# A decoder step on one core: how the five weight slots of the mixing part are divided

## The chip, the cores and the metric

The kernel runs on one core of a Trainium2 chip. A core has TensorE (matrix products; loading its weights is shown as a lane of its own, PEld), VectorE (DVE), ScalarE (ACT), GpSimd (POOL) and SyncE (SP), which here does nothing but issue transfers. Each engine works through its own instructions in order and meets the others at semaphores. The metric is the device time of one execution in microseconds; lower is better.

## The reference, cut to what matters

One step of a decoder of two layers, for a prompt of 256 tokens and 8 samples of one token each: 264 columns in all, with a width of 1024. In each layer the middle part is the mixing part, with a feed-forward part on either side:

```python
def decoder_layer(x, c, ...):
    mod = (silu(c) @ w_ada + b_ada)              # adaLN: 9 vectors of 1024 a sequence
    x = sub_out(x, swiglu(sub_in(x, 0), ffn_up[0], ffn_down[0]), 0, 0.5)
    h = sub_in(x, 1)
    pa, pb, pg = split_cols(h @ w_in, ...)       # the projection
    ya = rwkv7_branch(pa, ...)                   # 16 heads of 64
    yb = gdn_branch(pb, ...)                     # 8 heads of 128
    g_a, g_b = split(sigmoid(pg), 2)
    merged = (g_a * ya + g_b * yb) @ w_out
    x = sub_out(x, merged, 1, 1.0)
    x = sub_out(x, swiglu(sub_in(x, 2), ffn_up[1], ffn_down[1]), 2, 0.5)
```

All inputs and outputs are float32. `w_ada`, the weights of the adaLN vectors, depends only on the conditioning `c`, so its products can be taken anywhere ahead of their use.

## The kernel before

All weights come through one buffer, `ring`: five slots of 128 x 1024 float32, 512 KB each. The plan (`weight_plan`) is one list of tiles in the order of their use. `ring_slots` gives each tile the slot, of those open to its kind, whose last user comes earliest in the plan, and remembers that user as `before[n]`. SyncE sorts all loads by `before[n]` and issues them in that order (L760, in `load`), each behind a wait on the semaphore `lin_done` until TensorE has ended the product of that user. In the feed-forward parts every kind may use all five slots. In the mixing part an adaLN block may use slot 4 alone, a tile of the projection (`in`, `ab`, `zg`) slots 0 to 3.

A tile of the projection goes through three engines. ScalarE casts it into one of three buffers `w_hi` (`high`, L639), as soon as it is loaded and the product three tiles before has ended. VectorE subtracts the cast part and leaves the rest in the slot (`low`, L647). TensorE then takes 24 products of 128 x 128 with 264 columns (`linear`; every matmul is made by the helper at L776): cast weight by cast input, cast weight by rest of the input, rest of the weight by cast input. ScalarE and VectorE do this two tiles ahead: where they come to the tile of a turn, their code first casts (or subtracts) the tile of two turns later, and only then takes the result of the turn's own product:

```python
ahead(act, high, (l, kind, i))
act.wait_ge(lin_done.sem, done((l, kind, i)))
...
act.activation(pa[:, i, :], src, ACT.Copy, scale=ncol[...])
```

An adaLN block (a unit of 256 x 512) is not split: TensorE reads the slot itself in 4 small matmuls (8 rows of the trace: a product in plain float32 shows as two), once the load is in (`ada_piece`, group `bank<-ring,c`).

The mixing part is a loop over 91 turns, written out by hand for each engine. In turns 0 to 51, 54 to 61 and 67 to 82 TensorE begins with one projection tile (`dense`), and other work of the turn follows; the last in a turn is an adaLN piece (`mix_pieces`): one in each turn up to 89 in layer 0, one in every second turn up to 78 in layer 1. Four of five pieces read a block; the fifth sums up.

Turns 5 to 29 are the preparation stretch of the RWKV branch: `prep(j, s)` for eight pairs of heads j, each three turns after the last. I name the three turns of a group by what follows the projection on TensorE. In turn B (s = 1) it is one matmul of the sum of squares. In turn C (s = 2) TensorE has nothing more; there VectorE works out the operands of the pair, the eight operations up to `ops_ready`, and ahead of these it takes the shift of that turn's projection (helper L1733) and the subtraction for the tile two turns on. In turn A (s = 3) TensorE, behind the projection, waits for `ops_ready` and takes the products of the pair, 41 small matmuls (82 rows), the first with `ones_half`. The operations of VectorE in these turns are recorded at the helpers L1730 and L1733.

Turns 30 to 51 are the inversion stretch (`invert`, matmuls at L553, L561 and L566, VectorE at L591 and L600), beside the projection tiles of the other branch. From turn 79 the samples' own steps are in the loop.

Of the kernel before, what the change touches and what calls it, by code (L numbers as in the profile page):

```python
# [43 lines left out]
RING = 5  # L44
# [125 lines left out]
def ring_slots(plan, in_mixing):  # L170

    ended, count = [-1] * RING, [0] * RING
    slot, before, nth_load = [], [], []
    for n, (_, kind, _) in enumerate(plan):
        own = range(RING)
        if n in in_mixing:
            own = (RING - 1,) if kind == "ada" else range(RING - 1)
        s = min(own, key=lambda s: ended[s])
        slot.append(s)
        before.append(ended[s])  # L180
        ended[s] = n
        count[s] += 1
        nth_load.append(count[s])
    return slot, before, nth_load
# [5 lines left out]
def build(nc, I, O):  # L190
    ctx = ExitStack()
    with ctx:
# [417 lines left out]
        xs_rows = part(big, WORK + 2176, P)  # L610
        plan, in_mixing = weight_plan()
        slot, before, nth_load = ring_slots(plan, in_mixing)
        where = {key: n for n, key in enumerate(plan)}
        splits = [key for key in plan if key[1] != "ada"]
# [1664 lines left out]
```

## Time and profile before

| | |
|---|---|
| median of 3 runs | 2522.92 us (2517.0 to 2530.67) |
| the profiled execution | 2525.17 us |
| its span in the profile | 2523.4 us |
| granted TensorE clock, mean | 0.903 |
| TensorE busy | 2264.7 us (90%) |
| VectorE busy | 1302.0 us (52%) |
| ScalarE busy | 927.0 us (37%) |
| preparation stretch, as read below | layer 0 from 296 to 480 us, layer 1 from 1536 to 1720 us |
| later turns of layer 0, as read below | from 580 to 740 and from 740 to 870 us |

The profile is of one execution. Its page shows busy times by engine, forty slices of the span, the chain of work that ended last, and the costliest groups of instructions; the trace behind it can be asked for the waits of an engine, for a timeline, or for busy times in given windows. In a row, `bank<-ring,c` is what an instruction writes and reads, in the program's names, and in brackets stand the idle time of the engine just ahead of it and what ended it. `SPq` is a transfer's issue on SyncE's queue; `x2` in a timeline joins two like instructions, with the time from the first one's start to the last one's end. The granted clock (PEclk) is 1.00 at 2.4 GHz and 0.50 at 1.2 GHz.

### The profile page before, as it was taken

To read this page: it belongs to the slowest core of one execution; us is meant where nothing else is said; L and a number is where in the kernel's file an instruction comes from. 1 tells how busy PE (TensorE), PEld (TensorE's weight loads), DVE (VectorE), ACT (ScalarE), POOL (GpSimd) and SP (SyncE) were. 2 spreads that over 40 slices of the span, in tenths; PEclk is the share of its full clock that TensorE was granted. 3 is DMA by queue.
4 is the path that set the end of the run, shared out by engine and by line. 5 is a ranking of instruction groups with operands and counts; after the bars stand their busy time and mean duration, and the time that the engine had idled before them with its cause. 6 is when DMAs were issued, how large, how long until landed. Compare 5 with 4: busy or idle time off the path is not lost.

```text
span 2523.4 us, 54714 instructions
## 1 busy us (share of the span) xinstructions
PE 2264.7 (90%) x24188; PEld 2035.3 (81%) x24188; DVE 1302.0 (52%) x2045; ACT 927.0 (37%) x1740; POOL 7.3 (0%) x38
## 2 busy tenths in 40 slices
PE   5999699999999997699969996999999989968997
PEld 3899578898878875589969995889988788657997
DVE  3554445554345424478556644555543652256863
ACT  2334353433455201333434344334435521042333
POOL 1000000000000000000000000000000000000000
PEclk7999899999999576799989998899989976778998
DMA  6777365554454412367636663434434331334863
GB/s 224 230 221 216 102 173 160 145 152 125 132 141 128 110 40 59 92 198 232 188 94 179 181 176 110 117 110 125 113 99 114 101 77 31 79 92 134 241 193 102
DMA packets 551995, 349.29 MB, mean 138 GB/s; under 512 B 17620, under 2 KB 512566, under 8 KB 550206
## 3 DMA queue, kind: packets, MB, share of 16 engines
q1 hardware_dynamic: 489344, 302.23, 41.9%
q10 hardware_dynamic: 62414, 43.55, 6.6%
q8 instruction: 191, 3.13, 0.5%
q14 instruction: 46, 0.38, 0.1%
HBM read 329.91 MB, written 16.14 MB: 137 GB/s over the span
## 4 chain that ended last, share of the span: by engine, by line
PE 76%; DVE 11%; ACT 4%; DMA 4%; issue 3%; ACTq 1%; SPq 0%; DVEq 0%
PE bank L776 67%; DMA ring<-in_w_ada 3%; PE bank L566 3%; PE bank L553 3%; PE bank L561 3%; DVE big L1730 1%; DVE h L1730 1%; DVE far L1730 1%; DVE y L1730 1%; DVE h_r L1730 1%; DVE ring_r L647 1%; DVE xT L1733 1%; ACT w_hi_r L639 1%; DVE h L1781 1%; DVE y L1733 1%
## 5 line engine op out<-in xcount | busy, mean ns | idle before, releaser
L776 PE MATMUL bank<-big_r,w_hi_r 128*128 128x264 f32 x4160 | 1074.7, 293 | 85.4 <-DVE h_r L1730 75.3
L776 PE MATMUL bank<-big_r,ring_r 128*128 128x264 f32 (+1 forms) x3456 | 993.7, 288 | 0.0
L776 PEld LDWEIGHTS bank<-big_r,w_hi_r 128*128 128x128 f32 x4160 | 747.9, 191 | 153.5 <-DVE h_r L1730 78.9
L776 PE MATMUL bank<-h_r,w_hi_r 128*128 128x264 f32 x2752 | 796.8, 290 | 0.0
L647 DVE TENSOR_TENSOR ring_r<-ring,w_hi_r 128x1024 fp32r<-128x1024 f32 (+2 forms) x440 | 524.1, 1195 | 463.9 <-ACT w_hi_r L639 460.4
L776 PEld LDWEIGHTS bank<-big_r,ring_r 128*128 128x128 f32 (+1 forms) x3456 | 662.5, 192 | 1.0
L639 ACT CAST w_hi_r<-ring 128x1024 fp32r<-128x1024 f32 (+2 forms) x440 | 451.8, 1027 | 544.9 <-PE bank L776 371.3
L776 PEld LDWEIGHTS bank<-h_r,w_hi_r 128*128 128x128 f32 x2752 | 529.8, 193 | 1.3
L776 PE MATMUL bank<-big,far 64*64 64x64 f32 (+2 forms) x1440 | 153.7, 263 | 0.0
L1730 DVE TENSOR_TENSOR big<-big,bank 128x264 f32<-128x264 f32 (+4 forms) x146 | 66.8, 464 | 116.8 <-PE bank L776 96.9
L776 PEld LDWEIGHTS bank<-big,far 64*64 64x64 f32 (+1 forms) x1440 | 121.1, 142 | 7.2 <-issue 6.9
L776 PE MATMUL bank<-ring,c 128*32 128x256 f32 x1152 | 97.4, 418 | 26.1 <-DMA ring<-in_w_ada 22.7
L776 PE MATMUL bank<-big 128*64 128x64 f32 (+4 forms) x704 | 96.2, 292 | 12.7 <-DVE big L1730 11.0
L553 PEld LDWEIGHTS bank<-far 64*64 64x64 f32 x2304 | 82.3, 154 | 20.3 <-DVE far L600 11.8
L553 PE MATMUL bank<-far 64*64 64x32 f32 x2304 | 86.5, 236 | 12.7 <-DVE far L600 8.5
L776 PE MATMUL bank<-far 64*64 64x64 f32 (+2 forms) x928 | 95.9, 268 | 0.1
L776 PEld LDWEIGHTS bank<-big 128*64 128x64 f32 (+2 forms) x704 | 67.2, 174 | 35.5 <-DVE big L1730 15.6
L566 PE MATMUL bank<-far 64*64 64x32 f32 x2304 | 88.6, 238 | 2.5 <-issue 1.9
L776 PE MATMUL bank<-h,mean_all 128*128 128x264 f32 x160 | 48.2, 466 | 46.4 <-ACT h L1301 46.4
L566 PEld LDWEIGHTS bank<-far 64*64 64x64 f32 x2304 | 85.3, 158 | 4.7 <-DVE far L591 2.3
L776 PEld LDWEIGHTS bank<-far 64*64 64x64 f32 (+2 forms) x928 | 71.5, 157 | 13.7 <-issue 9.1
L776 PEld LDWEIGHTS bank<-h,mean_all 128*128 128x128 f32 x160 | 36.8, 236 | 56.7 <-ACT h L1301 49.0
(283 smaller groups left out, 2185.9 us busy)
## 6 DMA issues: line engine op xcount, KB each, us to landing
ring<-in_ffn_up SPq DMA_DIRECT2D x176, 512.0 KB, 4.3
ring<-in_w_in SPq DMA_DIRECT2D x148, 512.0 KB, 3.8
ring<-in_w_ada SPq DMA_DIRECT2D x144, 512.0 KB, 3.9
ring<-in_ffn_down SPq DMA_DIRECT2D x64, 512.0 KB, 3.8
far<-in_state_gdn_ssm ACTq DMA_DIRECT2D x28, 512.0 KB, 5.1
ring<-in_ffn_down SPq DMA_DIRECT2D x32, 384.0 KB, 3.3
ring<-in_w_out SPq DMA_DIRECT2D x16, 512.0 KB, 3.8
out_sample_gdn_ssm<-far ACTq DMA_DIRECT2D x16, 512.0 KB, 4.2
```

Of the source, the lines that this page charges most:

```text
L553: i = pe.matmul(banks[2][hf, u * 32:(u + 1) * 32].rearrange("p (a t) -> p a t", t=1 << n), lt[hf, u, :], unit_cols(t_b[hf, u, :], n, 0), s ...
L561: i = pe.matmul(banks[4][hf, u * 32:(u + 1) * 32].rearrange("p (a t) -> p a t", t=1 << n), tt_b[hf, u, :], unit_cols(x_b[hf, u, :], n, 0), ...
L566: i = pe.matmul(banks[3][hf, u * 32:(u + 1) * 32].rearrange("p (a t) -> p a t", t=1 << n), x_b[hf, u, :], unit_cols(tt_b[hf, u, :], n, 1), ...
L639: act.copy(w_hi[:, m % HI, 0:size], ring[:, slot[n], 0:size]).then_inc(hi_ready.sem, hi_ready.one())
L647: dve.tensor_tensor(ring_r[:, slot[n], 0:size], w, w_hi[:, m % HI, 0:size].bitcast(F32), ALU.subtract).then_inc(lo_ready.sem, lo_ready.one())
L776: return pe.matmul(out, lhsT, rhs, start=start, stop=stop)
L1730: return dve.tensor_tensor(out, a, b, op)
L1733: return dve.scalar_tensor_tensor(out, a, s, b, op0, op1)
L1781: dve.tensor_scalar(h[:, j, 0:NPR], h[:, j, 0:NPR], mod_a[:, NT * s + j, 0:1], modv[:, 3 * NT * s + j, 0:1], ALU.mult, ALU.add)
```

## The change

Inside the mixing part adaLN blocks may use slots 3 and 4, and the projection's tiles slots 0 to 2.

```diff
--- before.py
+++ after.py
@@ -174,7 +174,7 @@
     for n, (_, kind, _) in enumerate(plan):
         own = range(RING)
         if n in in_mixing:
-            own = (RING - 1,) if kind == "ada" else range(RING - 1)
+            own = (RING - 2, RING - 1) if kind == "ada" else range(RING - 2)
         s = min(own, key=lambda s: ended[s])
         slot.append(s)
         before.append(ended[s])
```

The instructions of TensorE, VectorE, ScalarE and GpSimd stay as they are, in kind and order. What changes is the user whose end releases a load, and so the order in which SyncE issues loads. On SyncE where layer 0's first feed-forward part ends (`in_ffn_down` are its last tiles, `in_w_in` the projection's, `in_w_ada` adaLN blocks, `lin_done` the end of a product), before:

```order
L760 DMA ring<-in_ffn_down 128x8x128 [waits lin_done] x2
L760 DMA ring<-in_ffn_down 128x6x128 [waits lin_done]
L760 DMA ring<-in_w_in 128x8x128 [waits lin_done]
L760 DMA ring<-in_w_ada 128x2x512 [waits lin_done]
L760 DMA ring<-in_w_in 128x8x128 [waits lin_done] x2
L768 DMA big<-in_rwkv_w 64x1024 [waits lin_done]
```

On SyncE at the same place in the changed kernel:

```order
L760 DMA ring<-in_ffn_down 128x8x128 [waits lin_done] x2
L760 DMA ring<-in_ffn_down 128x6x128 [waits lin_done]
L760 DMA ring<-in_w_ada 128x2x512 [waits lin_done] x2
L760 DMA ring<-in_w_in 128x8x128 [waits lin_done] x2
L768 DMA big<-in_rwkv_w 64x1024 [waits lin_done]
```

The first two projection tiles stand behind two adaLN blocks now, where the first stood ahead of the only one, and the third is no longer among the loads ahead of `in_rwkv_w`.

On SyncE at the start of layer 1's mixing part, behind the two transfers of `in_rwkv_w` and `in_rwkv_a`, before:

```order
L768 DMA big<-in_rwkv_a 64x1024
L760 DMA ring<-in_w_in 128x8x128 [waits lin_done] x2
L760 DMA ring<-in_w_ada 128x2x512 [waits lin_done]
L760 DMA ring<-in_w_in 128x8x128 [waits lin_done] x2
L760 DMA ring<-in_w_ada 128x2x512 [waits lin_done]
```

On SyncE at the same place in the changed kernel:

```order
L768 DMA big<-in_rwkv_a 64x1024
L760 DMA ring<-in_w_ada 128x2x512 [waits lin_done]
L760 DMA ring<-in_w_in 128x8x128 [waits lin_done]
L760 DMA ring<-in_w_ada 128x2x512 [waits lin_done]
L760 DMA ring<-in_w_in 128x8x128 [waits lin_done] x2
L760 DMA ring<-in_w_ada 128x2x512 [waits lin_done]
```

Each adaLN block stands one projection tile earlier or more, since a block is released by the block two before it, and a projection tile by the tile three before it.

## Rows read from the trace of the kernel before

**Rows 1.** parts 4 and 5 of the page: chain by line; one costliest group

```profile
PE bank L776 67%; DMA ring<-in_w_ada 3%; PE bank L566 3%; PE bank L553 3%; PE bank L561 3%; DVE big L1730 1%; DVE h L1730 1%; DVE far L1730 1%; DVE y L1730 1%; DVE h_r L1730 1%; DVE ring_r L647 1%; DVE xT L1733 1%; ACT w_hi_r L639 1%; DVE h L1781 1%; DVE y L1733 1%
...
L776 PE MATMUL bank<-ring,c 128*32 128x256 f32 x1152 | 97.4, 418 | 26.1 <-DMA ring<-in_w_ada 22.7
```

**Rows 2.** waits of TensorE, four stretches: us in total, times, longest us

```profile
PE bank L776 <- DMA ring<-in_w_ada: 9.6, 11, 1.5
...
PE bank L776 <- DMA ring<-in_w_ada: 4.4, 4, 2.3
...
PE bank L776 <- DMA ring<-in_w_ada: 4.7, 2, 4.4
...
PE bank L776 <- DVE big L1730: 9.7, 8, 3.0
```

**Rows 3.** timeline of one group in layer 1, 1666 to 1676 us

```profile
1666.83 3.71 SPq L760 DMA_DIRECT2D ring<-in_w_in  x2
...
1668.80 1.05 ACT L639 CAST w_hi_r<-ring 128x1024 fp32r<-128x1024 f32 x1
...
1669.88 1.23 DVE L647 TENSOR_TENSOR ring_r<-ring,w_hi_r 128x1024 fp32r<-128x1024 f32 x1 [1.99 <-ACT w_hi_r L639]
...
1670.17 0.48 ACT L1382 ACTIVATE big<-bank,ncol 128x264 f32<-128x264 f32 x1 [0.32 <-PE bank L776]
...
1671.03 0.48 DVE L1733 SCALAR_TENSOR_TENSOR big<-bank,pcol,big 128x255 f32<-128x255 f32 x1
...
1674.60 0.70 PE L776 MATMUL bank<-far,ones_half 128*128 128x256 f32 x2 [0.79 <-DVE big L1730]
```

**Rows 4.** windows: the end of the mixing part, layer 0 and layer 1

```profile
821.22:877.72 56.50, 50.56 (x935) 44.92 (x935) 30.39 (x32) 10.83 (x19) 0.00 (x0) 0.58 0.40 105
2045.04:2096.03 50.99, 41.30 (x878) 39.87 (x878) 30.30 (x32) 9.37 (x15) 0.00 (x0) 0.60 0.23 54
```

**Rows 5.** part 6 of the page: DMA issues

```profile
ring<-in_w_in SPq DMA_DIRECT2D x148, 512.0 KB, 3.8
```

**Rows 6.** windows: products and the next projection, four groups; one inversion stretch

```profile
1582.29:1597.77 15.48, 15.48 (x111) 15.03 (x112) 5.39 (x10) 2.46 (x6) 0.00 (x0) 0.57 0.01 3
1605.57:1614.56 8.99, 8.99 (x107) 8.59 (x108) 4.79 (x8) 2.27 (x5) 0.00 (x0) 1.00 0.25 73
1622.87:1632.42 9.55, 9.55 (x115) 8.74 (x116) 5.23 (x8) 2.27 (x5) 0.00 (x0) 1.00 0.39 108
1691.90:1706.10 14.20, 14.20 (x115) 12.94 (x116) 5.11 (x8) 2.63 (x6) 0.00 (x0) 0.64 0.26 74
1860.79:1874.50 13.71, 13.71 (x162) 12.53 (x162) 8.79 (x19) 3.18 (x6) 0.00 (x0) 0.50 0.14 41
```

**Rows 7.** timeline of TensorE: first row of products, with idle time ahead

```profile
364.45 0.70 PE L776 MATMUL bank<-far,ones_half 128*128 128x256 f32 x2 [0.57 <-DVE big L1730]
...
456.12 0.70 PE L776 MATMUL bank<-far,ones_half 128*128 128x256 f32 x2 [0.57 <-DVE big L1730]
...
1582.29 0.70 PE L776 MATMUL bank<-far,ones_half 128*128 128x256 f32 x2 [3.00 <-DVE big L1730]
...
1605.57 0.70 PE L776 MATMUL bank<-far,ones_half 128*128 128x256 f32 x2 [0.59 <-DVE big L1730]
...
1691.90 0.70 PE L776 MATMUL bank<-far,ones_half 128*128 128x256 f32 x2 [1.28 <-DVE big L1730]
...
1860.79 0.50 PE L553 MATMUL bank<-far 64*64 64x32 f32 x5 [2.55 <-DVE far L600]
```

**Rows 8.** timelines of SyncE's queue and of ScalarE, 262 to 275 us

```profile
263.89 0.37 SPq L760 DMA_DIRECT2D ring<-in_w_ada  x1
266.80 3.27 SPq L760 DMA_DIRECT2D ring<-in_w_in  x2
...
270.56 1.05 ACT L639 CAST w_hi_r<-ring 128x1024 fp32r<-128x1024 f32 x1 [2.65 <-DMA ring<-in_w_in]
271.89 0.38 ACT L1332 COPY y<-bank 128x264 f32<-128x264 f32 x1 [0.29 <-PE bank L776]
```


## The prediction

> **What bounds the kernel now.** I read the page's chain first, then TensorE's waits stretch by stretch, then the timeline of one group of turns. The reader is to see three things.
>
> TensorE's matmul line L776 alone makes up 67% of the chain that ended last; the adaLN blocks' loads are on that chain with 3% [rows 1]. So what counts is what stops TensorE, and how fast it is clocked.
>
> In layer 0's mixing part TensorE waits for adaLN loads: 9.6 us in the preparation stretch, 4.4 and 4.7 us in the two later stretches [rows 2]. In layer 1, with an adaLN piece only every second turn, the preparation stretch has no such wait; TensorE waits there for VectorE, 9.7 us in 8 times [rows 2]. The 18.7 us of layer 0 are all that the second adaLN slot can remove directly, 0.7% of the span.
>
> The third thing is the chain inside the preparation stretch. Its turns come in threes: B (projection, then one small matmul), C (projection, then VectorE's long step alone), A (projection, then TensorE's products, which need what VectorE made in C). One such chain in layer 1, from the end of projection B [rows 3]: SP issues the load that this end releases (of the tile four later) at 1666.83; ScalarE casts the tile of the next B at 1668.80; VectorE subtracts at 1669.88; ScalarE evicts C at 1670.17; VectorE's step runs from 1671.03; TensorE starts the products at 1674.60, after 0.79 us idle. So B's end to the products takes 7.8 us, of which 5.8 us lie between the start of the cast and the products, with hardly a pause; TensorE itself was ready after 7.0 us.
>
> **The change part by part.** Nothing moves on TensorE, ScalarE or VectorE; SP's loads get other slots, so other releases.
>
> *The adaLN side.* A block's load is now released by the piece two before it, not by the last one. A full turn then covers it. What goes: in the first turns of layer 0, 2.8 us (two waits of the stretch's 9.6; the rest of the 9.6 lies inside the groups of three, and there VectorE's step is late next, so I count it with the periods below); later 4.4 and 4.7 us. What is late next there is TensorE's own work in the first; in the last, VectorE's sample steps: layer 0 needs 56.50 us from the last projection to the next stage and layer 1, without adaLN pieces, 50.99 [rows 4], so the gain there lies between 0 and 5.5 us and I take the 4.7. Gain: 2.8 + 4.4 + 4.7 = 11.9 us.
>
> *The projection side.* With four slots a projection's load is released by the tile four before it, with three by the tile three before. For the tile of the next B, which ScalarE casts in turn C, that is B itself. ScalarE works in order: behind that cast stand the eviction of C and all of A; VectorE's subtraction waits for the cast, and behind it stand the shift of C and the long step. A load of a projection tile takes 3.8 us (median) from issue to landing [rows 5]. So the cast can start 3.8 us after B's end, where it started 2.0 us after it (1668.80 against 1666.83), and the products start 3.8 + 5.8 = 9.6 us after B's end, where it was 7.8. The casts of turn B have long pauses ahead of them (the products lie between), and those of turn A delay an eviction that nothing waits for before VectorE's step is over: nothing for both.
>
> Per period, from products to products: the products with the next projection B take 9.0 us without an adaLN piece and 9.55 with one [rows 6]. New period in layer 1: 9.6 + 9.3 = 18.9, against (1674.60 - 1605.57)/4 = 17.26 [rows 3, 7]; 1.6 us in each of 7 periods, 11.2 us. In layer 0: 9.6 + 9.55 = 19.15, against (456.12 - 364.45)/5 = 18.33 [rows 7]; 0.8 us in 7 periods, 5.7 us. The very first group of each layer is later by its own table load and isn't touched. Should the load be hidden after all, the term is zero, and in layer 0 negative (below).
>
> In the inversion stretch, turns 30 to 51, the same lateness exists, but there TensorE's own inversion steps stand between two projections and cover it; I count nothing. If that cover failed as it does in the preparation stretch, 1.6 us in three turns, the 22 turns would pay 12 us a layer. Below nothing it can't go: there is no wait for adaLN loads in these turns to win back but what the later 4.4 us hold.
>
> *The start of layer 0's mixing part.* SP now issues two adaLN loads ahead of the first two projection tiles, so the second of these tiles goes when the second of the pair of 266.80 now goes, at 266.80 + 3.27 - 0.37 = 269.7 (0.37 us is one issue), and not at 266.8 [rows 8]. With the 3.8 us it lands at 273.5, and with 1.05 us its cast ends at 274.6. Behind the cast on ScalarE stands the eviction of the FFN's last output tile, which began at 271.89. The whole chain to the next normalisation is behind that: 2.7 us lost.
>
> *The clock.* This is the largest term and the least certain. TensorE will stand idle before the products for 9.6 - 7.0 = 2.6 us in layer 1. In layer 0 one more adaLN piece lies in these turns, 97.4 us / 144 = 0.7 us each [rows 1], so 1.9 us. The trace shows what such an idle time does: after 3.00 us ahead of the products at 1582.29 the granted clock over products and projection was 0.57, and they took 15.48 us, not 9.0; after 2.55 us at 1860.79 it was 0.50 (that is 1.2 GHz, not 2.4) for 13.7 us. After 1.28 us at 1691.90 it fell to 0.64, and 14.20 us stand against 9.55; after 0.59 us at 1605.57 it stayed at 1.00 [rows 6, 7]. One fall costs 15.48 - 8.99 = 6.5 or 14.20 - 9.55 = 4.7 us; I take 5.5. In layer 1 six of the seven groups are new to it (one is slow already): 6 x 5.5 = 33 us. In layer 0, with about 1.9 us, I count half of seven: 3.5 x 5.5 = 19.2 us. The bounds are 0 and 13 x 6.5 = 84.5 us.
>
> Sum: -11.9 + 11.2 + 5.7 + 2.7 + 33 + 19.2 = 59.9 us. The profiled execution took 2525.17 us (span 2523.4, 1.8 us around it), 0.1% above the median of 2522.92; on that median it gives 2583 us.
>
> The row of adaLN waits has a rule on its side. The Trainium skill (Trainium Kernel Development and Optimization, Best Practices) says to double-buffer so that transfers overlap with compute; by it alone the second adaLN slot is right, and the result is the rival of the faster kernel, below. The rule counts the buffer that is added and not the one that is taken; the rows weigh both.
>
> **The rivals.**
>
> Faster: the projection loads stay hidden. Then the adaLN gain is whole: 11.9 us, and in layer 0 the periods fall to what those without an adaLN wait take, 8.0 (7.8 and the piece that layer 0 has more, part of it hidden) + 9.55 = 17.6, 0.75 us in each of 7; less the 2.7 us of the start: -14.4 us, 2508.5 us. For it: TensorE has waits in layer 0 that surely go. Against it: it needs the load to land within 2.0 us of its issue, and the median is 3.8 [rows 5].
>
> Slower, but without falls of the clock: 11.2 + 5.7 + 2.7 - 11.9 = +7.7 us, 2530.6 us. For it: the smaller of the two long idle times above is 2.55 us; layer 1's 2.6 us lie hardly beyond it, and layer 0's 1.9 us below. Against it: 1.28 us were enough once.
>
> Slower, with a fall in every group: 7.7 + 84.5 = +92 us, 2615 us. It decides itself in layer 0: if 1.9 us are enough there, as 1.28 us were once, this is the case. For it speaks that the products don't bring the clock back soon: at 1582.29 and 1691.90 the time over products and projection grew by half [rows 6]. Against it: 3.5 falls more than I count in layer 0 would have to come from idle times that no row shows.
>
> That the change does not do what it says: SP's order shows two adaLN loads ahead of the first projection tiles, so the two slots are in use from the start; I give it no chance of its own.
>
> **How the numbers follow.** Forecast (falls in most groups of layer 1, some of layer 0): 0.62, its own range 2555 to 2608. No falls: 0.18. Falls everywhere: 0.12. Faster: 0.08. The range of 8 in 10 has to take in the case without falls, and reaches from 2528 to 2608. A measurement of this kernel can tell about 0.5%, 12.6 us, from no change. Faster by more than that: 0.08. Slower: the forecast, the case with all falls, and 0.04 of the case without (a few falls are enough): 0.78. Within: the remaining 0.14.
>
> **What would show it.** The adaLN waits of TensorE in layer 0 should be under 3 us in all. In the preparation stretch ScalarE's cast in turn C should be ended by a DMA of a projection tile, 3.8 us after B's end, and TensorE's idle time before the products, put down to VectorE, should be 1.7 to 2.9 us. The periods should be 19 us where the clock stays and 24 to 25 us where it falls, and the granted clock of the stretch in layer 1 well under 1.00. The first FFN's last eviction in layer 0 should stand 2.7 us later after its matmul. The forecast is wrong if projection loads land within 2 us, if the idle time stays under 1.3 us, or if idle times of 2.6 us leave the clock at 1.00.

## The result, and the profile after

The changed kernel takes 2594.14 us in the median (2586.79 to 2596.98, four runs), the kernel before 2519.96 us on the same chip: a ratio of 1.0284, 95% interval 1.0242 to 1.0325, so 74.2 us slower, where 59.9 were forecast. The profiled execution of it took 2596.98 us (span 2595.2, against 2523.4), and the times below are its own.

The group of the adaLN pieces (part 5 of the page after):

```profile
L776 PE MATMUL bank<-ring,c 128*32 128x256 f32 x1152 | 100.2, 424 | 7.4 <-DMA ring<-in_w_ada 4.5
```

Against [rows 1] TensorE's idle time ahead of adaLN pieces fell from 26.1 to 7.4 us. So the change did what it says. The waits of TensorE after (us in total, times, longest), in the preparation stretch of layer 0 (296 to 520 us) and of layer 1 (1520 to 1810 us):

```profile
PE bank L776 <- DVE big L1730: 17.0, 8, 2.9
...
PE bank L776 <- DVE big L1730: 21.7, 8, 3.3
```

No wait for an adaLN load is left there. In its place stands a wait for VectorE: 17.0 us in layer 0, where before 3.1 us of it stood beside the 9.6 us for adaLN loads of [rows 2], and 21.7 us in layer 1, where it was 9.7. One group of layer 1 shows how it comes (timeline after, from the end of projection B; the group answers to [rows 3]):

```profile
1657.44 0.37 SPq L760 DMA_DIRECT2D ring<-in_w_in  x1
...
1661.34 1.05 ACT L639 CAST w_hi_r<-ring 128x1024 fp32r<-128x1024 f32 x1 [1.83 <-DMA ring<-in_w_in]
...
1662.30 0.48 ACT L1382 ACTIVATE big<-bank,ncol 128x264 f32<-128x264 f32 x1
...
1662.42 1.23 DVE L647 TENSOR_TENSOR ring_r<-ring,w_hi_r 128x1024 fp32r<-128x1024 f32 x1 [3.91 <-ACT w_hi_r L639]
...
1663.56 0.48 DVE L1733 SCALAR_TENSOR_TENSOR big<-bank,pcol,big 128x255 f32<-128x255 f32 x1
...
1667.14 0.80 PE L776 MATMUL bank<-far,ones_half 128*128 128x256 f32 x1 [2.70 <-DVE big L1730]
```

The load is issued at B's end, 1657.44. ScalarE's cast begins 3.9 us later, and the row says what ended its pause: a projection load. Behind it stand the eviction (L1382) and the subtraction (L647), then VectorE's shift (L1733) and long step, and at last the products, 9.7 us after B's end, with TensorE idle for 2.70 us. Before, the same stations were 2.0 and 7.8 us after B's end, with 0.79 us idle.

What such an idle time did to the clock, first in TensorE's timeline (the first row of the products of four groups), then in windows from there to the end of the next projection. A window's row gives its stretch and length, the busy time and number of instructions of TensorE, of its weight loads, of VectorE, ScalarE and GpSimd, and at its end the granted clock, the DMA share and GB/s:

```profile
373.84 0.48 PE L776 MATMUL bank<-far,ones_half 128*128 128x256 f32 x1 [2.15 <-DVE big L1730]
...
393.00 0.63 PE L776 MATMUL bank<-far,ones_half 128*128 128x256 f32 x1 [1.83 <-DVE big L1730]
...
1642.20 0.55 PE L776 MATMUL bank<-far,ones_half 128*128 128x256 f32 x1 [2.51 <-DVE big L1730]
...
1769.77 0.48 PE L776 MATMUL bank<-far,ones_half 128*128 128x256 f32 x1 [2.59 <-DVE big L1730]
```

```profile
373.84:383.39 9.55, 9.55 (x115) 8.74 (x116) 5.24 (x8) 2.27 (x5) 0.00 (x0) 1.00 0.31 91
393.00:410.06 17.06, 17.06 (x111) 16.30 (x112) 5.24 (x8) 2.53 (x8) 0.00 (x0) 0.51 0.08 25
1642.20:1657.41 15.21, 15.21 (x107) 14.48 (x108) 5.24 (x8) 2.26 (x5) 0.00 (x0) 0.55 0.08 22
1769.77:1779.32 9.55, 9.55 (x115) 8.74 (x116) 4.96 (x8) 3.10 (x9) 0.00 (x0) 1.00 0.25 72
```

This work takes 9.55 us at full clock (8.99 us without an adaLN piece, [rows 6]), and 14 to 17 us where the clock was half for most of it. Of the eight groups of layer 0 six ran slow so, where none did before; of layer 1 seven, where two did before (at 1582.29 and 1691.90). Not every idle time of this length was followed by a fall: 2.15 us at 373.84 and 2.59 us at 1769.77 were not, 1.83 us at 393.00 was. The Trainium skill (TensorE: Matmul & The Clock Gate, HAM oscillation — how this bites in real kernels) describes a kernel that waits for a load in every tile and begins every tile at half clock; these rows show a pattern like it in 13 of the 16 groups, though it is VectorE that TensorE waits for, with the load two engines further back.

The whole preparation stretch in windows, from the end of turn 8's projection to the end of turn 30's, layer 0 and then layer 1, before and after:

```profile
345.72:484.16 138.44, 129.19 (x1355) 114.95 (x1354) 76.40 (x140) 57.54 (x143) 0.00 (x0) 1.00 0.52 150
1579.30:1722.42 143.12, 133.42 (x1274) 123.30 (x1274) 77.56 (x145) 55.76 (x139) 0.00 (x0) 0.92 0.39 112
```

```profile
345.71:526.52 180.81, 163.86 (x1355) 146.42 (x1354) 77.23 (x145) 57.61 (x144) 0.00 (x0) 0.79 0.39 116
1613.70:1803.77 190.07, 168.34 (x1277) 156.16 (x1278) 77.84 (x146) 58.07 (x141) 0.00 (x0) 0.73 0.29 84
```

So 42.4 us were lost in layer 0's stretch and 47.0 in layer 1's, 89.3 in all, with the granted clock down from 1.00 to 0.79 and from 0.92 to 0.73. Outside these stretches the profiled execution gained 17.5 us: 8.1 us in layer 0 between turn 30 and the output projection and 9.5 us behind turn 30 in layer 1. The rest cancels: the first turns of layer 0's mixing part gained 3.7 us, their start lost 1.2, and 2.5 us were already lost at 212 us, ahead of everything that the change moves.

### The profile page after: what moved, and what is told of

Read it like the earlier page. It is cut to its first block, busy times and chain, and to the rows that moved or that the text cites. A ratio compares the mean times of both kernels' runs of the same rounds, so it can differ in the third digit from the quotient of the medians.

```text
span 2595.2 us, 54714 instructions
## 1 busy us (share of the span) xinstructions
PE 2325.6 (90%) x24188; PEld 2092.6 (81%) x24188; DVE 1301.6 (50%) x2045; ACT 927.3 (36%) x1740; POOL 7.4 (0%) x38
## 4 chain that ended last, share of the span: by engine, by line
PE 76%; DVE 11%; ACT 4%; DMA 4%; issue 4%; ACTq 1%; SPq 0%; DVEq 0%
PE bank L776 67%; PE bank L566 3%; PE bank L553 3%; DMA ring<-in_w_in 3%; PE bank L561 2%; DVE far L1730 1%; DVE big L1730 1%; ACT w_hi_r L639 1%; DVE h L1730 1%; DVE ring_r L647 1%; DVE h_r L1730 1%; DVE y L1730 1%; DVE xT L1733 1%; DVE h L1781 1%; DVE far L1733 1%
## 5 line engine op out<-in xcount | busy, mean ns | idle before, releaser
L647 DVE TENSOR_TENSOR ring_r<-ring,w_hi_r 128x1024 fp32r<-128x1024 f32 (+2 forms) x440 | 524.1, 1195 | 526.5 <-ACT w_hi_r L639 523.0
L776 PEld LDWEIGHTS bank<-h_r,w_hi_r 128*128 128x128 f32 x2752 | 536.8, 195 | 1.2
L776 PE MATMUL bank<-big,far 64*64 64x64 f32 (+2 forms) x1440 | 195.0, 297 | 0.0
L776 PEld LDWEIGHTS bank<-big,far 64*64 64x64 f32 (+1 forms) x1440 | 146.0, 160 | 9.2 <-issue 8.7
L553 PEld LDWEIGHTS bank<-far 64*64 64x64 f32 x2304 | 81.1, 152 | 19.2 <-DVE far L600 11.5
L566 PE MATMUL bank<-far 64*64 64x32 f32 x2304 | 87.4, 236 | 2.4 <-issue 1.9
```

Source lines behind the costliest of these rows:

```text
L553: i = pe.matmul(banks[2][hf, u * 32:(u + 1) * 32].rearrange("p (a t) -> p a t", t=1 << n), lt[hf, u, :], unit_cols(t_b[hf, u, :], n, 0), s ...
L566: i = pe.matmul(banks[3][hf, u * 32:(u + 1) * 32].rearrange("p (a t) -> p a t", t=1 << n), x_b[hf, u, :], unit_cols(tt_b[hf, u, :], n, 1), ...
L647: dve.tensor_tensor(ring_r[:, slot[n], 0:size], w, w_hi[:, m % HI, 0:size].bitcast(F32), ALU.subtract).then_inc(lo_ready.sem, lo_ready.one())
L776: return pe.matmul(out, lhsT, rhs, start=start, stop=stop)
```

## The experiments

The theory: a projection tile's load, now released by the tile three before, lands late; the cast and the subtraction that wait for it stand ahead of VectorE's step; the step is late, TensorE stands idle, and its clock falls. Rivals: the adaLN loads, issued earlier, do the harm; the clock falls for a reason of its own; the late load holds TensorE by itself.

**The lost slot alone.** The projection keeps three slots, the adaLN blocks have one, the fifth is used by no tile of the mixing part.

```diff
-            own = (RING - 2, RING - 1) if kind == "ada" else range(RING - 2)
+            own = (RING - 1,) if kind == "ada" else range(RING - 2)
```

> adaLN blocks have slot 4 alone again, the projection keeps slots 0 to 2, slot 3 stands idle in the mixing part. Theory (the projection's lost slot is the whole loss): the preparation stretch of layer 1 stays as in the changed kernel (products 9.7 to 9.9 us behind turn B's matmul, idle time ahead of them 2.5 to 2.9 us, six or seven falls of the clock), and layer 0 pays its adaLN waits again (12 to 19 us) beside falls: 2590 to 2615 us. Rival (the adaLN loads, issued earlier, crowd the projection's loads in SyncE's queue or on the DMA engines): with one adaLN slot the loss goes, 2520 to 2540 us.

Measured: 2587.43 us, ratio 1.0266 (1.0225 to 1.0307). The preparation stretches (windows, layer 0 and layer 1), and in layer 0 TensorE's waits from 296 to 520 us and the first row of one group's products:

```profile
349.93:507.04 157.11, 142.26 (x1354) 126.62 (x1354) 76.26 (x142) 57.12 (x144) 0.00 (x0) 0.91 0.46 132
1599.86:1781.06 181.20, 158.97 (x1274) 147.05 (x1274) 77.94 (x146) 56.15 (x140) 0.00 (x0) 0.77 0.31 88
```

```profile
PE bank L776 <- DMA ring<-in_w_ada: 10.8, 9, 2.3
...
PE bank L776 <- DVE big L1730: 8.7, 7, 2.2
```

```profile
396.14 0.48 PE L776 MATMUL bank<-far,ones_half 128*128 128x256 f32 x1 [0.28 <-DVE big L1730]
```

In layer 1 most of the loss stays with one adaLN slot (181.20 us, against 143.12 before and 190.07 with the change): the adaLN loads are not its cause. Nor do they delay the casts of layer 0: from its second group on these begin 3.9 to 4.1 us behind turn B's matmul here, and 4.0 to 4.7 us behind it in the changed kernel. Layer 0 gave something that neither theory said. With the adaLN waits back it is faster than the changed kernel, 157.11 against 180.81 us, and only two of eight groups ran slow. TensorE waits for the adaLN load in turn C (1.58 us at 392.11) and so reaches the products later: 0.28 us are left to wait at 396.14. The expected 2590 us and more were therefore somewhat too high. The wait that the change removes had filled the time that TensorE now spends idle ahead of the products.

**The idle time filled.** The changed kernel, with eight matmuls on constants ahead of the wait, into a part of PSUM that nothing reads.

```diff
+FILL = 8
...
                         if s == 3:
+                            pe.wait_ge(kkrs.sem, kkrs.at(j + 1))
+                            for _ in range(FILL):
+                                mm(banks[6][:, 384:512], ones_half[:, :], ident[:, :])
                             pe.wait_ge(ops_ready.sem, ops_ready.at(j + 1))
```

> The changed kernel with eight small matmuls (128x128, into a part of PSUM that nothing reads) on TensorE in turn A, between the projection and the wait for VectorE's operands; results are the same. They take about 2.6 us by the 128x256 rows, the length of the idle time. Theory (the idle time lets the clock fall, and the falls are about 63 of the 74 us): the granted clock stays at 1.00 over the products, turns from products to the next turn B take 9.4 us and not 14 to 17, the periods are 19 to 20 us; 2594 - 11 falls x 6 us = 2528 us, between 2520 and 2545. Rival (the clock falls for another reason, as the load on the chip, and the idle time only stands beside it): the falls stay, 2585 to 2605 us.

Measured: 2530.98 us, ratio 1.0046 (1.003 to 1.0061). The preparation stretches (windows), and TensorE's timeline in one group and the first row of another:

```profile
351.36:498.67 147.31, 143.75 (x1482) 129.37 (x1481) 77.10 (x144) 57.59 (x144) 0.00 (x0) 1.00 0.48 142
1585.73:1737.54 151.81, 143.01 (x1403) 133.37 (x1401) 77.95 (x147) 56.17 (x140) 0.00 (x0) 0.96 0.37 105
```

```profile
1608.95 0.48 PE L777 MATMUL bank<-far,ones_half 128*128 128x256 f32 x1 [1.47 <-DVE big L1734]
...
1650.24 1.95 PE L777 MATMUL bank<-ident,ones_half 128*128 128x128 f32 x16
...
1653.09 0.70 PE L777 MATMUL bank<-far,ones_half 128*128 128x256 f32 x2 [0.90 <-DVE big L1734]
```

Work that does nothing made the changed kernel 63 us faster. The operands come as late as without it (B's matmul at 1643.23, products 9.86 us later); only the clock differs, 1.00 and 0.96 in place of 0.79 and 0.73. It fell in one group, behind 1.47 us of idle time at 1608.95. Against the kernel before 8.9 and 8.7 us are left. In layer 0, where no group falls here or before, this is what the late operands cost by themselves, less the adaLN waits that went. In layer 1 one group falls here (15.2 us in place of 9.0) where two did before (15.5 and 14.2 in place of 9.4 and 9.6), so there the late operands cost some 4.5 us more than the 8.7, by an estimate from these times. The rest of the loss is the clock.

**The step made late in another way.** The kernel before, slots and loads as they were, and VectorE takes the first operation of its long step four times more.

```diff
+                            for _ in range(4):
+                                settle(stt(kkn, k, k_k[:, j:j + 1], rs_t, ALU.mult, ALU.mult))
                             stt(kkn, k, k_k[:, j:j + 1], rs_t, ALU.mult, ALU.mult)
```

> The kernel before, slots and loads untouched; only VectorE's long step in turn C is made longer by its first operation taken four times more (256 columns, some 0.45 us each by the rows of that step: about 1.8 us, with the same result). Theory (what costs is that VectorE's operands come late, whatever makes them late): idle time ahead of the products about 2.6 us in layer 1, the clock falls there in most groups, 7 x 1.8 + 6 falls x 6.5 = 52 us in layer 1; in layer 0, where adaLN waits make TensorE late too, 5 to 35 us: 2565 to 2605 us in all, idle times ended by VectorE and none by a projection load. Rival (the load and its slot matter by themselves): 14 x 1.8 us at most, 2530 to 2545 us with the clock at 1.00.

Measured: 2608.72 us, ratio 1.0351 (1.0328 to 1.0375), somewhat above the expected range. The five operations in VectorE's timeline, the first row of the products of two groups, and the preparation stretches:

```profile
1666.50 2.56 DVE L1733 SCALAR_TENSOR_TENSOR far<-big,pcol,far 128x256 f32<-128x256 f32 x5
```

```profile
402.97 0.48 PE L776 MATMUL bank<-far,ones_half 128*128 128x256 f32 x1 [0.95 <-DVE big L1730]
...
1646.17 0.64 PE L776 MATMUL bank<-far,ones_half 128*128 128x256 f32 x1 [2.87 <-DVE big L1730]
```

```profile
348.07:520.54 172.47, 151.63 (x1354) 134.63 (x1354) 91.43 (x173) 57.49 (x143) 0.00 (x0) 0.86 0.42 120
1614.01:1808.11 194.10, 167.54 (x1276) 155.52 (x1278) 93.23 (x177) 57.17 (x140) 0.00 (x0) 0.75 0.29 82
```

The five operations take 2.56 us where one takes 0.48, so the step is 2.1 us later (1.8 were expected). That alone, with every slot and load as before, costs more than the change did (87.4 us against 74.2), and the clock falls in all eight groups of layer 1. In layer 0 adaLN waits took up part of the delay again (0.95 us idle at 402.97, no fall there; four falls in eight groups).

**Cast and subtraction behind the step.** In turn C alone ScalarE evicts first and casts afterwards, and VectorE subtracts behind its long step; once in the changed kernel, once in the kernel before. `long_step(t)` is true in the eight turns C.

```diff
-                        ahead(act, high, (l, kind, i))
+                        if not long_step(t):
+                            ahead(act, high, (l, kind, i))
...
                         o.then_inc(out_taken.sem, out_taken.one())
+                        if long_step(t):
+                            ahead(act, high, (l, kind, i))
...
-                        ahead(dve, low, (l, kind, i))
+                        if not long_step(t):
+                            ahead(dve, low, (l, kind, i))
...
                             prep(j, t - PREP0 - 3 * j)
+                        if long_step(t):
+                            ahead(dve, low, (l, *TILES[tile_of(t)]))
```

> The changed kernel, and in turn C of each group ScalarE evicts first and casts the next turn B's tile behind it; VectorE subtracts behind its long step and not ahead of it. Theory (the late load costs only because the cast and the subtraction stand ahead of the eviction and of VectorE's step): products about 7.5 us behind turn B's matmul, idle time ahead of them at most 0.7 us, no more falls than before, adaLN waits gone: 2500 to 2515 us, faster than both. Rival (the late load holds TensorE by itself, whatever stands where): TensorE waits for the tile in turn B, the loss stays in good part, 2560 to 2595 us.

> The kernel before with the same move of cast and subtraction in turn C. Theory: there the cast delays the step by only some 0.3 us a group (subtraction ends 1671.11, eviction 1670.65), so 14 x 0.3 = 4 us and perhaps one fall of the clock less: 2508 to 2520 us; the adaLN waits of layer 0 stay (15 to 19 us). Rival (the order in turn C is worth as much here as in the changed kernel): 2495 to 2505 us.

Measured: 2501.05 us for the changed kernel with the move, ratio 0.992 (0.9903 to 0.9936), and 2509.4 us for the kernel before with it, ratio 0.996 (0.9945 to 0.9976). One group of the first in its timeline, again from B's end, and its preparation stretches:

```profile
1611.65 3.71 SPq L765 DMA_DIRECT2D ring<-in_w_in  x2
...
1615.00 0.48 ACT L1388 ACTIVATE big<-bank,ncol 128x264 f32<-128x264 f32 x1 [1.28 <-PE bank L781]
...
1615.44 1.05 ACT L644 CAST w_hi_r<-ring 128x1024 fp32r<-128x1024 f32 x1
...
1615.58 0.48 DVE L1741 SCALAR_TENSOR_TENSOR big<-bank,pcol,big 128x255 f32<-128x255 f32 x1 [2.86 <-ACT svx L1389]
...
1619.16 0.70 PE L781 MATMUL bank<-far,ones_half 128*128 128x256 f32 x2 [0.53 <-DVE big L1738]
```

```profile
345.29:479.45 134.16, 129.41 (x1354) 115.08 (x1354) 77.15 (x141) 57.55 (x144) 0.00 (x0) 1.00 0.53 156
1566.10:1695.56 129.46, 122.27 (x1274) 112.94 (x1274) 77.52 (x143) 56.20 (x140) 0.00 (x0) 1.00 0.43 123
```

The load is released as late as in the changed kernel, but nothing that TensorE needs soon stands behind it: the products begin 7.5 us after B's end, with 0.53 us idle, and the clock stays at 1.00 through both stretches. The late load by itself holds nothing. And the second adaLN slot is now worth what was looked for in it: of the two kernels with the move, the one with two adaLN slots is 8.4 us faster (2501.05 against 2509.4; its slowest run took 2502.34, the other's fastest 2508.08). The kernel before with the move keeps its waits for adaLN loads (from 296 to 870 us):

```profile
PE bank L781 <- DMA ring<-in_w_ada: 21.4, 18, 4.7
```

The Trainium skill's rule to double-buffer (Trainium Kernel Development and Optimization, Best Practices) thus pays here once the cast that waits for the late load no longer stands in front of the critical step: the 8.4 us are the second slot's, and the rest of the ratio of 0.992 is the move's own, which brought the kernel before to 0.996.

**The change outside the preparation stretch.** One adaLN slot and four others up to turn 29, two and three from turn 30 on.

```diff
+            ada = 1 if n in prepares else 2
-            own = (RING - 2, RING - 1) if kind == "ada" else range(RING - 2)
+            own = range(RING - ada, RING) if kind == "ada" else range(RING - ada)
```

> One adaLN slot and four for the projection up to turn 29, two and three from then on, so the change without the preparation stretch. Theory (all harm is in the preparation stretch; the later adaLN waits of layer 0, 4.4 and 4.7 us, go): periods as before, the later stretches of layer 0 5 to 10 us shorter: 2509 to 2516 us. Rival (three projection slots cost in the inversion stretch too, or what the adaLN waits give up goes to the next wait): 2518 to 2535 us.

Measured: 2509.64 us, ratio 0.9957 (0.994 to 0.9974). The preparation stretches are those of before:

```profile
349.10:486.91 137.81, 129.19 (x1355) 114.95 (x1354) 76.22 (x140) 57.49 (x143) 0.00 (x0) 1.00 0.53 151
1570.74:1713.88 143.14, 133.41 (x1274) 123.30 (x1274) 77.72 (x145) 55.53 (x139) 0.00 (x0) 0.92 0.39 112
```

But for the 1.2 us at the start of layer 0, all harm lies in the preparation stretch, and three projection slots cost nothing measurable in the inversion stretch.

## Why the prediction was right or wrong, point by point

The direction and the chain that leads to it came out as forecast; the size fell short, 59.9 against 74.2 us (71.8 between the two profiled executions), and the step that failed is the clock term of layer 0, 19.2 us where 34.3 were measured.

- **AdaLN side.** The waits went. Layer 0's first turns, from the end of turn 0's projection to that of turn 8, gained 3.7 us (2.8 forecast), and from turn 30 to the first tile of the output projection 8.1 us (4.4 + 4.7 = 9.1 forecast).
- **Projection side.** The cast was forecast 3.8 us after B's end and the products 9.6; in the group above they stand at 3.9 and 9.7. From turn B's matmul to the products the seven groups of layer 1 lost 11.6 us (11.2 forecast), those of layer 0 6.4 us (5.7 forecast).
- **Start of layer 0.** The eviction of the first feed-forward part's last tile came 2.9 us after the tile's end (274.37), where it had followed at once (2.7 forecast). The stations are those that were named. They stand 2.5 to 2.8 us later than forecast, but 2.5 of these are not the change's: the execution was as late already at its first such eviction (214.34 us, against 211.83 before), ahead of the first load that moved.

```profile
264.23 2.54 SPq L760 DMA_DIRECT2D ring<-in_w_ada  x2
269.31 3.27 SPq L760 DMA_DIRECT2D ring<-in_w_in  x2
...
276.34 1.04 ACT L639 CAST w_hi_r<-ring 128x1024 fp32r<-128x1024 f32 x1 [2.27 <-DMA ring<-in_w_in]
277.29 0.37 ACT L1332 COPY y<-bank 128x264 f32<-128x264 f32 x1
```

  Not all of the 2.9 us reached TensorE. The normalisation's next step on ScalarE had waited 1.42 us for TensorE before (at 275.46) and waits no more; it came 1.5 us late, and the first projection 1.2 us (305.80 against 302.05, less the 2.5). The term of 2.7 us was too large by 1.5.

- **The clock, layer 1.** Forecast: idle times of 2.6 us, six new falls, 33 us. Measured: 2.51 to 2.92 us, falls in six of the seven groups, and 34.9 us more over products and next projection. That the sum fits so well is partly luck. The six falls cost 39.5 us, 6.6 each and not 5.5; the one group that stayed at full clock (1769.77) is the one that was slow before (1691.90), and gave 4.6 us back.
- **The clock, layer 0: the step that missed.** I counted half of seven groups, 19.2 us. Five of the seven fell, at 5.6 us each: 28.1 us. The first group, which I had left out as untouched, fell too: 6.2 us. So 34.3 us. The idle time of 1.9 us was about right as a mean (1.45 to 2.91 us were measured in the seven groups); wrong was to count a fall behind only half of them. In the changed kernel 1.69, 1.83 and 1.89 us were each followed by a fall. And the account of the adaLN waits in these groups was incomplete: I counted them as hidden by the longer period, where the lost-slot experiment shows that they had kept TensorE from standing idle where it hurts. The length of the idle time alone could not give the count, and the trace before showed it: beside the 1.28 us that were followed by a fall (1691.90), these two were not (clock 1.00 over products and projection):

```profile
1622.87 0.48 PE L776 MATMUL bank<-far,ones_half 128*128 128x256 f32 x1 [1.28 <-DVE big L1730]
...
1657.24 0.48 PE L776 MATMUL bank<-far,ones_half 128*128 128x256 f32 x1 [1.33 <-DVE big L1730]
```

  What else decides whether the clock falls was not tried and stays open.
- **What was not in the sum.** Layer 1 behind turn 30 ran 9.5 us shorter. Of these, 6.2 us lie between the last projection's end and the output projection's first tile (191.93 us before), here after, and then in the changed kernel with the late cast, which has the same slots:

```profile
2123.26:2308.96 185.70, 153.09 (x1678) 126.47 (x1679) 77.95 (x131) 27.76 (x51) 0.00 (x0) 0.70 0.23 58
```

```profile
2016.74:2212.66 195.92, 165.41 (x1679) 136.55 (x1679) 78.08 (x131) 27.74 (x51) 0.00 (x0) 0.63 0.22 55
```

The same slots and the same work gave 185.70 us at a clock of 0.70 and 195.92 at 0.63, so this gain is not to be put down to the slots. What sets the clock in that part was not tried and stays open.

- **The rivals.** Slower without falls was priced at 2530.6 us; the kernel with the filled idle time, which is close to that case, took 2530.98, 10.8 us above the kernel before (2520.18 us there), where 7.7 were priced. That they agree so well is partly luck: that kernel has one fall less than the kernel before, which the price does not hold. The faster rival, 2508.5 us, needed the load to be hidden; the move of the cast made it harmless instead, and 2501.05 us came out. Falls in every group (2615 us) came within 21 us, and 11 of the 14 groups that were counted fell, where the forecast had 9.5.

## What to carry to other kernels

A buffer taken from one stream shifts the release of its loads, and what that costs is decided by what stands behind the waiting instruction on its in-order engine: before a slot is taken, look at what follows the cast, not only at whether the load has time. Work ahead of need (casts for two tiles later) belongs behind the step that the critical engine waits for, not in front of it. And a wait of an otherwise busy TensorE is dearer than its length: here some 19 us of late operands (turn B's matmul to the products, 16 groups) became 89 us by the clock, so a wait removed in one place can cost if it lets TensorE arrive early and stand idle in another.

## What the runs showed of the hardware

Idle matmuls paid: 16 rows of 0.12 us (1.95 us a group) took 63 us off the changed kernel by holding the granted clock at 1.00 and 0.96. The falls did not follow the length of the last idle time alone: behind 1.47 us (the filled kernel, 1608.95), 1.69 and 1.83 us the clock fell, behind 2.15 and 2.59 us it did not; and in the kernel before, of three idle times of 1.28 to 1.33 us, one was followed by a fall. In the changed kernel one fall cost 4.7 to 7.5 us over the products and the next projection, more than the idle time ahead of it each time.
